# A transposed copy of x, an on-chip 16-bit weight copy, and new opening, gate and closing stages in a gated-merge encoder block

**Trace summary.** The page is one execution under the profiler, slowest core; times in us unless marked ns, Lnnn a source line. Parts: engine busy times, 40 slices in busy tenths (PEclk is TensorE's granted clock), DMA queues, the critical chain, the costliest instruction groups (busy, mean ns, idle before and its releaser), DMA issues.

```text
span 2645.0 us, 33833 instructions; the slowest of 8 cores (2628.3 to 2645.0 us)
## 1 busy us (share of the span) xinstructions
PE 2495.4 (94%) x12080; PEld 1149.8 (43%) x12080; DVE 1224.6 (46%) x1370; ACT 890.2 (34%) x1245; POOL 558.0 (21%) x837
## 2 busy tenths in 40 slices
PE   0789899999999999999999999999999999999996
PEld 0434344444444444444444444444444444444442
DVE  0256523563246633555235642466325563446523
ACT  1312342234422353224432344222442244322211
POOL 1012311112112233112111123212211123311211
PEclk9989899999999999999999999999999999999998
DMA  9454564457544586446644577455654558545652
GB/s 192 86 78 67 118 111 79 95 97 163 106 70 100 112 178 105 75 104 139 132 81 85 111 163 128 72 101 113 153 98 70 113 113 171 84 82 113 132 76 96
DMA packets 122148, 288.57 MB, mean 109 GB/s; under 512 B 14080, under 2 KB 14208, under 8 KB 121472
## 3 DMA queue, kind: packets, MB, share of 16 engines
q0 software_dynamic: 92752, 183.02, 44.5%
q1 hardware_dynamic: 29232, 103.38, 11.6%
HBM read 418.99 MB, written 35.65 MB: 172 GB/s over the span
## 4 chain that ended last, share of the span: by engine, by line
PE 87%; DMA 5%; DVE 3%; ACT 2%; issue 2%; SPq 0%; DVEq 0%; POOLq 0%; ACTq 0%; POOL 0%
PE ps_z L545 64%; PE ps_z L563 14%; PE ps_z L728 6%; DMA sb_wsl<-ws 3%; DMA sb_cvec<-cvec 2%; PE ps_z L736 1%; PE ps_z L485 1%; ACT sb_hT L492 1%; ACT sb_xnb L466 1%; DMA y<-sb_xn 0%; DVE sb_xn L769 0%; DVE sb_t L608 0%; ACT sb_xnb L456 0%; DVE sb_t L601 0%; DVE sb_t L604 0%
## 5 line engine op out<-in xcount | busy, mean ns | idle before, releaser
L545 PE MATMUL ps_z<-sb_hT,sb_wsl 128*128 128x512 bf16 x8064 | 1776.0, 380 | 23.8 <-DMA sb_wsl<-ws 17.3
L545 PEld LDWEIGHTS ps_z<-sb_hT,sb_wsl 128*128 128x128 bf16 x8064 | 789.7, 98 | 981.1 <-issue 35.4
L290 POOL DMA_DIRECT2D sb_wsl<-ws x576 | 310.8, 540 | 1305.4 <-PE ps_z L545 966.6
L430 POOL TENSOR_TENSOR sb_nwt<-sb_nwt,sb_mhalf 128x1 f32<-128x1 f32 x128 | 127.3, 997 | 609.4 <-DVE sb_nwt L428 576.1
L563 PE MATMUL ps_z<-sb_ya,sb_wsl 128*128 128x512 bf16 x1024 | 234.1, 382 | 11.2 <-DVE sb_ya L671 11.2
L563 PE MATMUL ps_z<-sb_yb,sb_wsl 128*128 128x512 bf16 x1024 | 231.4, 379 | 0.0
L690 DVE TENSOR_TENSOR sb_t<-ps_z,sb_t 128x1024 f32<-128x1024 f32 x64 | 78.4, 1225 | 329.3 <-ACT sb_t L688 329.3
L728 PE MATMUL ps_z<-sb_wo,sb_mg 128*128 128x512 bf16 x896 | 201.5, 379 | 0.0
L587 DVE SCALAR_TENSOR_TENSOR sb_v<-ps_z,sb_cvec,sb_t 128x1024 f32<-128x1024 f32 x64 | 82.2, 1284 | 233.5 <-PE ps_z L545 233.4
L688 ACT ACTIVATE sb_t<-ps_z,sb_cvec 128x1024 f32<-128x1024 f32 x64 | 71.3, 1114 | 336.0 <-PE ps_z L545 336.0
L594 ACT ACTIVATE sb_t<-ps_z,sb_cvec 128x1024 f32<-128x1024 f32 x64 | 71.3, 1114 | 325.1 <-PE ps_z L545 325.0
(11 more groups left out here) (85 smaller groups left out, 1521.8 us busy)
## 6 DMA issues: line engine op xcount, KB each, us to landing
sb_wsl<-ws POOLq DMA_DIRECT2D x576, 256.0 KB, 4.1
sb_xn<-x SPq DMA_DIRECT2D x64, 512.0 KB, 5.9
y<-sb_xn SPq DMA_DIRECT2D x64, 512.0 KB, 2.8
sb_xt<-x SPq DMA_DIRECT2D x58, 512.0 KB, 5.3
sb_wsl<-wf POOLq DMA_DIRECT2D x56, 256.0 KB, 3.1
sb_wo<-wo POOLq DMA_DIRECT2D x32, 256.0 KB, 5.6
sb_t<-x SPq DMA_DIRECT2D x6, 512.0 KB, 37.1
sb_ya<-adaw POOLq DMA_DIRECT2D x1, 2048.0 KB, 22.1
```

Source lines behind the costliest of these rows:

```text
L290: lambda e, dst=dst, src=src: e.dma_start(out=dst[:].rearrange("p k n -> p (k n)"), in_=src),
L430: P.op("pool", lambda e: e.tensor_tensor(out=y, in0=a, in1=mhalf[:, 0:1], op=ALU.pow), reads=[bnw, bconst], writes=[bnw])
L545: ins = e.matmul(Z[zb][:, sblk * 512:(sblk + 1) * 512], w[:, k, :], hT[hb][:, k, sblk * 512:(sblk + 1) * 512], start=(k == 0), stop=(k == 7))
```

**Starting point.**

| what | value |
|---|---|
| time, median of 3 runs | 2649.74 us (2647.41 to 2878.87) |
| profiled execution, its time | 2646.51 us |
| span of its slowest core (7); all cores | 2645.0 us; 2628.3 to 2645.0 us |
| PE / VectorE / ScalarE / GpSimd busy | 2495.4 / 1224.6 / 890.2 / 558.0 us |
| mean granted TensorE clock, core 7 | 0.988 |
| DMA engines: software queue, hardware queue | 183.02 MB at 44.5% of 16 engines' span; 103.38 MB at 11.6% |

**Task.**

```python
c_act = silu(c)
shift, scale, gate = split(c_act @ ada_w + ada_b, 3)                 # (B, D) each, D = 1024
h = rmsnorm(x, norm_g) * (1.0 + scale[:, None, :]) + shift[:, None, :]
z = h @ w_in + b_in                                                  # (B, S, 8192), S = 2048
a_v, a_g, b_B, b_C, b_v, b_g, m_a, m_b = split_cols(z)               # 1024 columns each
y_a = multiscale_pool_residual(a_v, pool_w) * pool_scale * silu(a_g)
o_a = y_a @ w_out_a
y_b = b_B * causal_depthwise_conv(b_C * b_v, conv_w, conv_b) * silu(b_g)
o_b = y_b @ w_out_b
merged = sigmoid(m_a) * o_a + sigmoid(m_b) * o_b
x = x + gate[:, None, :] * (merged @ w_o)
return rmsnorm(x, final_g)
```

**Modification.** The host passes a second, transposed copy of x. From pass 1 on, `hT` is made of it: a piece of 128 channels by 1024 tokens is loaded, multiplied on VectorE by the channel's factor and by a row of reciprocal norms (`rb`, computed from token tiles of x, written to DRAM and read back as a broadcast), and shifted and cast by ScalarE. The weights pass through the casting DMA once; each slot is written to DRAM as bf16 (`keep_w`), and later passes load that copy on SyncE's queue, into 8 slots. In the opening the modulation weights come in 8 column pieces; after each piece one channel block of `hT` is modulated and used at once for the first three projection chunks, which run side by side. The gate is one product with the 4 conditioning vectors as the stationary operand, written to DRAM and read back as a broadcast. The closing stage stores and reloads its tiles some steps later, and in the last pass has 8 buffers, loaded ahead. The first pass takes three convolution chunks before the fold, and one fewer between its pooling steps.

```diff
-NSLOT = 5
+NSLOT = 8
...
+    xt_d = dt_in("xT", [8, 128, NT])
...
-    adaw_d = dt_in("adaw", [3, 128, 8192])
+    adaw_d = dt_in("adaw", [8, 128, 2048])
+    adag_d = dt_in("adag", [128, 8192])
...
-    wf_d = nc.dram_tensor("wf", [8, 128, 1024], BF16, kind="Internal").ap()
+    wb_d = nc.dram_tensor("wb", [NWS + 8, 128, 1024], BF16, kind="Internal").ap()
+    rs_d = nc.dram_tensor("rs", [NPASS, 1024], F32, kind="Internal").ap()
+    gd_d = nc.dram_tensor("gd", [nseq, 1024], BF16, kind="Internal").ap()
...
             if p == 0:
-                out = [conv[0], ("fold", 0), conv[1]]
+                out = conv[0:3] + [("fold", 0)]
                 for i in range(8):
                     out.append(pool[i])
-                    if i + 2 < 8:
-                        out.append(conv[i + 2])
+                    out += conv[i + 3:i + 4]
...
+            if n < first:
+                P.dma("pool", "w%d" % slot,
+                      lambda e: e.dma_start(out=dst[:].rearrange("p k n -> p (k n)"), in_=ws_d[at]),
+                      writes=[bws[slot]])
+            else:
+                P.dma("sp", "v%d" % slot,
+                      lambda e: e.dma_start(out=dst[:].rearrange("p k n -> p (k n)"), in_=wb_d[at]),
+                      reads=[bwb[at]], writes=[bws[slot]])
+            if extras:
+                extras.pop(0)()
...
+        def keep_w(n):
+            if n >= first:
+                return
+            slot = n % NSLOT
+            at = place[stream[n][1]]
+            P.dma("sp", "k%d" % slot,
+                  lambda e: e.dma_start(out=wb_d[at], in_=wsl[slot][:].rearrange("p k n -> p (k n)")),
+                  reads=[bws[slot]], writes=[bwb[at]])
+
...
+        def head():
+            P.dma("act", "s0", lambda e: e.dma_start(out=cvec[:], in_=cv_d), writes=[bcv])
+            P.dma("act", "s1", lambda e: e.dma_start(out=cT[:], in_=cT_d), writes=[bcT])
+            for t in range(8):
+                buf, bb = stage[t]
+                P.dma("sp", "xs%d" % t,
+                      lambda e, buf=buf, t=t: e.dma_start(out=buf[:], in_=x_d[t * 128:(t + 1) * 128, :]),
+                      writes=[bb])
...
-            P.dma("sp", "s0", lambda e: e.dma_start(out=cvec[:], in_=cv_d), writes=[bcv])
-            P.dma("sp", "s1", lambda e: e.dma_start(out=cT[:], in_=cT_d), writes=[bcT])
-            P.dma("sp", "s3", lambda e: e.dma_start(out=fgbc[:], in_=bc_d[1:2, :].to_broadcast([128, 1024])),
-                  writes=[bfg])
-            for i in (0, 1):
-                P.dma("pool", "sa%d" % i,
-                      lambda e, i=i: e.dma_start(out=pieces[i][:].rearrange("p k n -> p (k n)"), in_=adaw_d[i]),
-                      writes=[bpieces[i]])
-            for n in range(NSLOT):
+            load_ada(0)
+            for n in range(3):
                 issue_w(n)
...
+            def front(t):
+                buf, bb = stage[t]
+                s = t % 2
+                P.op("act", lambda e: e.activation(out=junk[:], in_=buf[:], func=AF.Square,
+                                                   accum_out=nwt[:, 8 * s:8 * s + 1]),
+                     reads=[bb], writes=[bjunk, bnwp[s]])
+                rstd(nwt[:, 8 * s:8 * s + 1], nwt[:, 8 * s + 1:8 * s + 2], [bnwp[s]], bnwt[s])
+
+            def back(t):
+                buf, bb = stage[t]
+                s = t % 2
+                xnb = XNB[s]
+                P.op("dve", lambda e: e.tensor_scalar(out=xnb, in0=buf[:], scalar1=nwt[:, 8 * s + 1:8 * s + 2],
+                                                      scalar2=None, op0=ALU.mult),
...
+                if s == 0:
+                    P.op("dve", lambda e: e.tensor_copy(out=dst, in_=PT), reads=[bZ[zb]], writes=[braw[t]])
+                else:
+                    P.op("act", lambda e: e.activation(out=dst, in_=PT, func=AF.Copy),
+                         reads=[bZ[zb]], writes=[braw[t]])
+
+            front(0)
+            for t in range(8):
+                if t + 1 < 8:
+                    front(t + 1)
...
+        def head_z():
...
+            def ada(m):
...
+                P.op("dve", lambda e: e.tensor_scalar(out=hT[0][:, m, :], in0=hT[0][:, m, :],
+                                                      scalar1=Asc[:, m, 0:1], scalar2=mod[:, m, 0:1],
+                                                      op0=ALU.mult, op1=ALU.add),
+                     reads=[bmod[m]] + braw, writes=[bhT[0][m]])
+
+            def zk(m):
+                def mm(e):
+                    ins = None
+                    for n, zb in zip(ns, zbs):
+                        for sblk in range(2):
+                            ins = e.matmul(Z[zb][:, sblk * 512:(sblk + 1) * 512], wsl[n % NSLOT][:, m, :],
+                                           hT[0][:, m, sblk * 512:(sblk + 1) * 512], start=(m == 0), stop=(m == 7))
+                    return ins
+                P.op("pe", mm, reads=[bws[n % NSLOT] for n in ns] + [bhT[0][m]], writes=[bZ[z] for z in zbs])
+
+            ada(0)
+            for m in range(8):
+                if m + 1 < 8:
+                    ada(m + 1)
+                zk(m)
+            extras.append(lambda: P.dma(
+                "pool", "spw", lambda e: e.dma_start(out=pw.rearrange("p g k n -> p (g k n)"), in_=pw_d),
...
+                    "pool", "swv%d" % g,
+                    lambda e: e.dma_start(out=mg[:, 2 * g:2 * g + 2, :].rearrange("p k n -> p (k n)"),
+                                          in_=wvt_d[:, g * 2048:(g + 1) * 2048]), writes=[bwvt[g]]))
+            for n in ns:
+                issue_w(n + NSLOT)
+            return zbs
...
+        def gate():
...
+            def mm(e):
+                ins = None
+                for h in range(2):
+                    for k in range(8):
+                        ins = e.matmul(Z[zb][0:nseq, h * 512:(h + 1) * 512], scb[:, k, :],
+                                       mg[:, k, h * 512:(h + 1) * 512], start=(k == 0), stop=(k == 7))
+                return ins
+            P.op("pe", mm, reads=badg + [bscb], writes=[bZ[zb]] + bmg)
...
-            for b in range(nseq):
-                zb = next_z()
-                for k in range(8):
-                    s_ = (b * 8 + k) % 2
-                    P.op("dve", lambda e, s_=s_, k=k, b=b: e.tensor_copy(
-                        out=gbt[:, s_, :], in_=mod[:, 16 + k, b:b + 1].to_broadcast([128, 128])),
-                        reads=[bmodg], writes=[bgbt[s_]])
-                    P.op("pe", lambda e, s_=s_, k=k, zb=zb: e.matmul(Z[zb][:, k * 128:(k + 1) * 128], gbt[:, s_, :],
-                                                                    ident[:], start=True, stop=True),
-                         reads=[bgbt[s_], bconst, bcv, bpw, bfg], writes=[bZ[zb]])
...
+                 reads=[bZ[zb], bXF[0]], writes=[bXF[1]])
+            P.dma("sp", "gd", lambda e: e.dma_start(out=gd_d, in_=res[0:nseq, :]), reads=[bXF[1]], writes=[bgd])
             load_wo(0)
...
+        def load_wo(b):
+            P.dma("sp", "gb", lambda e: e.dma_start(out=gbc[:], in_=gd_d[b:b + 1, :].to_broadcast([128, 1024])),
...
+            def scale_k(k):
+                P.op("dve", lambda e: e.tensor_tensor(out=wo[:, k, :], in0=wo[:, k, :], in1=gbc[:], op=ALU.mult),
+                     reads=[bwo[k], bgbc], writes=[bwo[k]])
...
+            src = x_d[p * TP:(p + 1) * TP, :].rearrange("(q t) d -> t q d", t=8)[t]
+            P.dma("sp", "xt%d" % s, lambda e: e.dma_start(out=XT[s][:], in_=src), writes=[bXT[s]])
...
+        def prep_r(p):
+            q = p % 2
+            rstd(stat[:, q, :], stat[:, 2, :], [bst[q]], bst[2])
+
+        def prep_rb(p):
+            P.dma("sp", "rs", lambda e: e.dma_start(out=rs_d[p].rearrange("(q t) -> q t", t=8), in_=stat[:, 2, :]),
+                  reads=[bst[2]], writes=[brs[p]])
+            P.dma("sp", "rb", lambda e: e.dma_start(out=rb[:], in_=rs_d[p:p + 1, :].to_broadcast([128, 1024])),
+                  reads=[brs[p]], writes=[brb] + (bXNB if p == 1 else []))
+
+        def load_xf(p, fc):
+            s = fc % 2
+            P.dma("sp", "xf%d" % s,
+                  lambda e: e.dma_start(out=XF[s][:], in_=xt_d[fc][:, p * TP:(p + 1) * TP]), writes=[bXF[s]])
+
+        def prep_back(p, fc):
+            s = fc % 2
             hb = p % 2
             b = (p * TP) // SEQ
...
-            def tr(e):
-                ins = None
-                for fc in range(8):
-                    ins = e.transpose(PT[:, fc, :], xnb[:, fc * 128:(fc + 1) * 128], ident[:])
-                return ins
-            P.op("pe", tr, reads=[bXNB[s], bconst], writes=[bPT])
...
-                ins = None
-                for fc in range(8):
-                    ins = e.activation(out=hT[hb][:, fc, t * 128:(t + 1) * 128], in_=PT[:, fc, :],
-                                       func=AF.Identity, scale=Asc[:, b, fc:fc + 1], bias=mod[:, fc, b:b + 1])
-                return ins
-            P.op("act", ev, reads=[bPT, bmod], writes=[bhT[hb][t]] + (bwv if p == 1 else []))
...
```

(206 more changed lines are left out.)

526 lines of the change are left out of this document (199 added, 327 removed).

**Predicted.** TensorE was taken to bound the kernel nearly everywhere; savings of 34 + 15 + 18 + 15 + 40 = 122 us lead from 2650 to about 2527 us, range 2500 to 2570.

**Outcome.** Change in run time: -4.5%.

The changed kernel took 2527.3 us in its profiled execution, against 2646.5 before; the ratio is 0.955, with a 95% interval of 0.953 to 0.957, so it is about 119 us, or 4.5%, faster. The forecast was 2527 us, range 2500 to 2570.

The account below looks back on a forecast made before the run.

Parts of the forecast that it names:

- opening, to four chunks done: Start of the kernel: first three chunks done near 55 us against about 105, less some 10 us of TensorE waiting; 40 us net.
- gate stage: Gate stage, TensorE busy 15.6 of 28 us at clock 0.63: one product of 16 matmuls gives back about 18 us.
- transposes of passes 1 to 7: Passes 1 to 7: the 448 transposes take 34.1 us of TensorE time, and removing them saves 34 us.
- waits for weights: Projections wait 17.3 us for weights; 16-bit copies on the other queue, into 8 slots, remove most, say 15 us.
- end of the span: TensorE idle for the last 25 us; with 8 tiles loaded ahead about 10 remain, so 15 us come back.
- The rival of the forecast: SyncE's in-order queue delays weights or `hT` some 9 us in each of 8 passes: 70 us lost, near 2600; within 2%, 0.06.

**Why the prediction was right.**

The time is right, and so are the direction and the kind of each of the five savings. Counted off the two traces, they are:

| term | forecast | measured | from |
|---|---|---|---|
| opening, to four chunks done | 40 | 44.1 | 109.5 to 65.4 us |
| gate stage | 18 | 18.5 | TensorE held 20.9, now 3.8; 1.4 from the two chunks behind it |
| transposes of passes 1 to 7 | 34 | 25 | 56 sets of 0.44 us |
| waits for weights | 15 | 20.6 | 17.3 of waits, and 3.3 from slower chunks behind two of them |
| end of the span | 15 | 10.4 | TensorE idle 24.8 us, now 14.4 |
| sum | 122 | 118.6 | spans differ by 119.3 |

That the forecast of 2527 us was met to the microsecond is luck: the transposes and the end of the span were put 9 and 5 us too high, the waits for weights and the opening 6 and 4 us too low, and the rest of the difference lies in the starting point (2650 us in the forecast, 2646.5 in the profiled execution).

**The main cause of the faster time** is TensorE starting its projections earlier, 44 of the 119 us; and more than half of that is not the new opening as such but two late small loads, the vector constants and the conditioning vectors. Before, the vector constants were issued behind eight tiles of x and landed 44.7 us later; the first VectorE instruction waited for them, and the norms of the tiles behind it. With these two small loads alone moved to the front, on ScalarE's queue, the kernel before started its first projection at 69.6 us in place of 93.1 and was about 27 us faster (21 to 32). Changing also the order of the other loads brought four finished chunks from 85.9 to 80.9 us, and the column pieces with the chunks interleaved account for the rest, down to 65.4, by difference.

**Sizes that were off.** The opening's estimate had two errors that largely cancel. It was reckoned by bytes: 9.2 MB at 195 GB/s, three chunks done near 55 us, then 10 us of waiting for weights. In fact the three chunks were done at 60.5 us and no wait for weights followed. The DMA engines were indeed busy throughout (share 0.99 from 5 to 44 us), but from 10 us to the end of these three chunks no load ended a wait on the chain that set the time: the last tile was transposed at 41.4 us, at the pace of the chain of square, norm and transposition, and 6.8 us of that chain are GpSimd issuing twelve loads from 25.3 to 32.0 us, with the next tile's power instruction behind them:

```profile
25.25 1.64 POOL L400 DMA_DIRECT2D sb_ya<-adaw  x3
26.85 2.57 POOL L400 DMA_DIRECT2D sb_yb<-adaw  x4
29.41 2.66 POOL L303 DMA_DIRECT2D sb_wsl<-ws  x5
32.03 1.58 POOL L395 TENSOR_TENSOR sb_nwt<-sb_nwt,sb_mhalf 128x1 f32<-128x1 f32 x2
```

The transposes were mis-sized: the step took their busy time, 34.1 us, for what they cost. Busy time holds the modelled end of each group, which overlaps the next one. The starts tell the cost; from the kernel before:

```profile
938.55 0.61 PE L485 MATMUL ps_z<-sb_ident,sb_xnb 128*128 128x128 bf16 x8
938.99 3.62 PE L563 MATMUL ps_z<-sb_ya,sb_wsl 128*128 128x512 bf16 x16
```

That is 0.44 us for eight, or 55 ns each at a granted clock of 1.00, 25 us in all. The Trainium skill, page "TensorE: Matmul & The Clock Gate", section "Wait — 56ns, not 53.3ns?", gives 55.6 ns from start to start for 128 columns at the full clock; the trace agrees. When 448 transposes were put back into the changed kernel, it took 40 us more, but 14 of them were new waits for VectorE to free a PSUM tile, which the kernel before did not have with its own transposes.

At the end of the span 10 us were expected to remain and 14.4 did: add, square, norm and scale took until 2517.6 us, and 8 more passed until the last store was complete.

**A mechanism that was wrong.** The forecast put the end of the waits for weights down to the 16-bit copy on another queue as much as to the 8 slots. With the changed kernel's weights loaded by casting DMAs in every pass, through 8 slots, it took 2525.5 to 2528.8 us, no more than with the copy, and TensorE waited for no weights on any core. So the copy was not needed.

With the copy but 5 slots it took 2552.8 us, and its slowest core waited 18.5 us for weights. 11.4 of them lie in the first pass, where the kernel before has no such wait on any core; they are new, and what makes them (the earlier start, or the slots being written out) was not tested. In the later passes, which use the copy, the waits were 5.8 us on the mean of the 8 cores (2.5 to 7.4), against 10.8 in the kernel before (4.6 to 17.3), in one execution each. So at 5 slots the copy, or GpSimd's lighter work that came with it, took away about half of the old waits on average, and none on core 0 (6.7 against 4.6); going from 5 to 8 slots took away all that were left. Whether 8 slots alone would have done it in the kernel before was not run. What could delay a load before the change is seen in GpSimd's timeline of the kernel before: three loads are issued in one go, behind a power instruction that had waited for VectorE. At 945 us TensorE waits for weights; that it waited for one of these three is argued, not shown.

```profile
934.38 0.55 POOL L430 TENSOR_TENSOR sb_nwt<-sb_nwt,sb_mhalf 128x1 f32<-128x1 f32 x1 [3.37 <-DVE sb_nwt L428]
934.94 1.63 POOL L290 DMA_DIRECT2D sb_wsl<-ws  x3
```

**The other side.** The rival of the forecast, SyncE's queue delaying weights or `hT` by some 9 us in each pass, did not happen: TensorE has no wait for either in the changed kernel, on any core.

Closing stage and gate: the new gate alone, put into the kernel before, saved about 16 us: 18.5 us at the stage itself, less 2.6 us that came back at a later wait for VectorE. The deeper buffers of the last pass were not tried alone; their 10.4 us are read from the two traces.

**What to carry to other kernels.**

Where TensorE is nearly always busy, a saving can be counted off the trace term by term, if each is taken from starts and not from busy time. Look first at which load ends the first wait: 84 KB of constants issued behind 4 MB cost 23.5 us of the opening here, nearly as much as 448 transposes. Once they came early, the chain ran through the load of a table that is not needed until the closing stage. And before weights are copied to a smaller type to feed an engine faster, try more slots; here 8 slots left no wait for weights, with the copy or without it.

**What the runs showed of the hardware.**

- A 68 KB load issued behind eight tiles of 512 KB on SyncE's queue landed after 44.7 us; issued first on ScalarE's queue it landed after 6.0 us, while the same tiles were on their way. The Trainium skill, page "DMA: Bandwidth & Descriptors", section "Queues, rings and completion order", says that each DMA engine takes turns between the queues that have work; the runs agree with it, but they changed the order of issue along with the queue, so they do not show which of the two did it.
- An idle TensorE sometimes cost more than its idle time. In the old gate stage, of tiny matmuls with waits between them, the granted clock fell to 0.50, the 1.2 GHz level (from 180 to 196 us), and the two chunks behind it took 8.4 us in place of 6.9. After two of the seven waits for weights, of 3.5 and 2.4 us, it also fell to 0.50, and one chunk took 5.3 us in place of 3.6; after the other five, one of them 3.7 us long, it stayed at 1.00 and the chunk took 3.6. So the length of the wait does not decide it. These rows are of the kernel before:

```profile
1256.96 3.61 PE L545 MATMUL ps_z<-sb_hT,sb_wsl 128*128 128x512 bf16 x16 [3.73 <-DMA sb_wsl<-ws]
...
1568.09 5.30 PE L545 MATMUL ps_z<-sb_hT,sb_wsl 128*128 128x512 bf16 x16 [3.50 <-DMA sb_wsl<-ws]
```

- The casting loads kept the 16 DMA engines busy for 43.5% of the span with 168 MB landed; with most weights as 16-bit copies on the hardware queue, all of that queue's 303 MB took 37.8%. TensorE set the pace in both.
